# A bidirectional RWKV/mLSTM step with experts: first mixes from neighbour sums and a scaled copy, low-rank products between receptance tiles, an output projection with early weights

### What is the reference?

```python
xpad = jnp.pad(xa, ((0, 0), (1, 1), (0, 0)))
xx = 0.5 * (xpad[:, :-2] + xpad[:, 2:]) - xa
xr, xw, xk, xv, xi, xg = (xa + xx * p['rwkv_mu'][j] for j in range(6))
r = (xr @ p['rwkv_w_r'])
w = -softplus(-(p['rwkv_w0'][d] + tanh(xw @ p['rwkv_w1'][d]) @ p['rwkv_w2'][d])) - 0.5
a = sigmoid(p['rwkv_a0'][d] + (xi @ p['rwkv_a1'][d]) @ p['rwkv_a2'][d])
```

```python
merged = sigmoid(ga) * (ya @ p['rwkv_w_proj']) + sigmoid(gb) * (yb @ p['mlstm_w_proj'])
x = x + gate1 * (merged @ p['w_out'])
h = rmsnorm(x, p['norm2_g']) * (1 + scale2) + shift2     # then the router's logits
```

### What was edited?

Five edits, in three stages.

In the projections, VectorE no longer makes `xx` whole before the first four mixes. ScalarE writes (1 - mu) · x into the mix slot (`keep_part`), VectorE adds the neighbours and then does one operation, mix = neighbours · mu/2 + slot (`first_mix`). The step that turns the neighbour sums into `xx` (`differences`) comes after the four mixes. The second set of low-rank products goes between the receptance tiles, two behind each; the receptance mixes move up into the first set; the load of the gate's weights moves down.

```diff
-    work += [("rank", 1, p, d) for p in range(4) for d in range(2)]
-    work += [("proj", "r", 2, 2 + f) for f in range(4)]
+    for f in range(4):
+        work += [("proj", "r", 2, 2 + f), ("rank", 1, f, 0), ("rank", 1, f, 1)]
-    mixes = {0: [4, 5], 1: [6], 2: [7], 10: [8], 12: [9], 14: [10], 16: [11]}
+    mixes = {0: [4, 5], 1: [6], 2: [7], 4: [8], 5: [9], 7: [10], 8: [11]}
-                if n == at[("proj", "r", 2, 2)]:
+                if n == at[("proj", "k", 3, 6)]:
@@ VectorE
+            def first_mix(k):
+                dve.wait_ge(shift_sum, 2 * k + 3)
+                dve.wait_ge(kept_set, 2 * k + 3)
+                own.did(dve.scalar_tensor_tensor(mix[:, k % 2], xx[:, k], half_w[:, k:k + 1], mix[:, k % 2], ALU.mult, ALU.add))
+                dve.sem_inc(mixed, 1)
...
-            w_rest(0)
             for k in range(4):
-                shifted(k)
-                make_mix(k)
+                neighbours(k)
+                if k == 0:
+                    w_rest(0)
+                first_mix(k)
                 if k >= 1:
                     split_mix(k - 1)
             split_mix(3)
+            dve.wait_ge(mix_own, 4)
+            for k in range(4):
+                differences(k)
@@ ScalarE
+            def keep_part(k):
+                if k >= 2:
+                    act.wait_ge(mix_split, k - 1)
+                    act.wait_ge(mix_hi_set, k - 1)
+                for s, (first, width) in enumerate(STREAMS):
+                    x = xa_col(first)
+                    act.activation(mix[:, k % 2, first:first + width], c.xa[:, k, x:x + width], ACT.Copy, scale=keep_w[:, k:k + 1]).then_inc(kept_set, 1)
+            act.wait_ge(kept_set, 1)
+            keep_part(0)
+            keep_part(1)
             w_high(0)
             for q in range(4):
                 mix_high(q)
+                if q + 2 < 4:
+                    keep_part(q + 2)
```

```diff
-        self.rkn, self.sa = sb("rkn", [P, 2, 3, PIECE]), sb("sa", [P, 2, 2, PIECE])
+        self.slots_b, self.slots_k = (PIECES, UNITS) if alone else (2, 2)
+        self.rkn, self.sa = sb("rkn", [P, self.slots_b, 3, PIECE]), sb("sa", [P, self.slots_k, 2, PIECE])
...
-        if k >= 2:
+        if k >= self.slots_k:
             sp.wait_ge(self.kna_set, k - 1)
...
                     u.a_side(dve, k - 1)
+                    u.edge(dve, k - 1)
...
-                        o.edge(act, j)
...
                     o.a_side(pool, j - 1)
+                    o.edge(pool, j - 1)
```

```diff
+                if n in (9, 12):
+                    half = (n - 9) // 3
+                    sp.dma_start(c.wo[half], io["w_out"][:, :, 512 * half:512 * half + 512]).then_inc(wo_in, 16)
             sp.wait_ge(rows_stored, 16)
+            sp.wait_ge(wo_in, 32)
@@ rows, SP
-            for n, (half, k) in enumerate(slices):
-                if n >= 2:
-                    sp.wait_ge(wo_split, n - 1)
-                sp.dma_start(wo[:, n % 2], io["w_out"][:, k, 512 * half:512 * half + 512]).then_inc(wo_in[n % 2], 16)
...
+            for s in range(2):
+                for r in range(3):
+                    sp.dma_start(rep[:, r, s], c.mod_rows[2 * r + s].partition_broadcast(P)).then_inc(rep_in, 16)
...
+            sp.wait_ge(wo_split, KD)
+            for t in range(3):
+                load_x(t)
@@ rows, PE
             for t in range(TILES + 2):
-                if t >= 2:
-                    logits(t - 2)
                 if t < TILES:
                     project(t)
                 if 1 <= t < TILES + 1:
                     turn(t - 1)
+                if t >= 2:
+                    logits(t - 2)
@@ rows, VectorE
-                if t >= 2:
-                    logit(t - 2)
+                if t >= 3:
+                    logit(t - 3)
```

More of the change, by code:

```diff
@@ L1328, with __init__ @@
 class Operands:
-    def __init__(self, c, ctx, sem, p, tag, exps_in_psum=False):
+    def __init__(self, c, ctx, sem, p, tag, alone=False):
         nc = c.nc
@@ L1345, in __init__ @@
         self.src = sb("src", [P, PIECE])
-        self.rkn_in, self.sa_in = [sem(f"u_rkn_in{i}") for i in range(2)], [sem(f"u_sa_in{i}") for i in range(2)]
+        self.rkn_in, self.sa_in = [sem(f"u_rkn_in{i}") for i in range(self.slots_b)], [sem(f"u_sa_in{i}") for i in range(self.slots_k)]
         (self.cum_set, self.edge_set, self.eneg_set, self.epos_set, self.kd_part, self.kd_set, self.kna_set, self.kn_set,
@@ L1379, in wait_rkn @@
     def wait_rkn(self, engine, b):
-        engine.wait_ge(self.rkn_in[b % 2], 16 * (b // 2 + 1))
+        engine.wait_ge(self.rkn_in[b % self.slots_b], 16 * (b // self.slots_b + 1))
     def wait_sa(self, engine, k):
-        engine.wait_ge(self.sa_in[k % 2], 16 * (k // 2 + 1))
+        engine.wait_ge(self.sa_in[k % self.slots_k], 16 * (k // self.slots_k + 1))
     def sums(self, dve, k):
@@ L1419, in key_part, with edge @@
             act.wait_ge(self.kds_set, k // 2)
-        act.activation(self.kd[:, k % 2], self.sa[:, k % 2, 1], ACT.Identity, bias=self.c.one_less_ka[:, self.p:self.p + 1],
+        act.activation(self.kd[:, k % 2], self.sa[:, k % self.slots_k, 1], ACT.Identity, bias=self.c.one_less_ka[:, self.p:self.p + 1],
                        scale=self.vec("rwkv_k_a")).then_inc(self.kd_part, 1)
-    def edge(self, act, k):
+    def edge(self, engine, k):
         b, d = divmod(k, 2)
         at = 0 if d == 0 else RC - 1
-        act.wait_ge(self.kn_set, b + 1)
-        act.activation(self.out(self.ar, k, 0)[:, :, at], self.chunked(self.kn[:, :])[:, :, at], ACT.Copy).then_inc(self.edge_set, 1)
+        engine.wait_ge(self.kn_set, b + 1)
+        engine.tensor_copy(self.out(self.ar, k, 0)[:, :, at], self.chunked(self.kn[:, :])[:, :, at]).then_inc(self.edge_set, 1)
     def keys(self, pool, k):
@@ L1469, in r_side @@
         engine.wait_ge(self.eneg_set, k + 1)
-        engine.tensor_tensor(self.out(self.ar, k, 1), self.chunked(self.rkn[:, k // 2 % 2, 0]), self.chunked(self.eneg[:, k % 2]), ALU.mult).then_inc(self.r_set, 1)
+        engine.tensor_tensor(self.out(self.ar, k, 1), self.chunked(self.rkn[:, k // 2 % self.slots_b, 0]), self.chunked(self.eneg[:, k % 2]), ALU.mult).then_inc(self.r_set, 1)
     def ends(self, dve, k):
@@ L1608, in phase_d_first @@
         sem = semaphores(nc, ctx, "f0_")
-        u = Operands(c, ctx, sem, 0, "f0_", exps_in_psum=True)
+        u = Operands(c, ctx, sem, 0, "f0_", alone=True)
         px = ctx.enter_context(nc.psum_tensor("f0_px", [P, 512], F32))
@@ L1642, in _ @@
                 u.exps(act, k)
-                u.edge(act, k)
         @block.gpsimd
@@ L2308, in phase_e_rows @@
         junk = ctx.enter_context(nc.psum_tensor("o_junk", [P, D], F32))
-        wo_in, r_in, rep_in = [sem(f"wo_in{i}") for i in range(2)], sem("r_in"), sem("rep_in")
+        r_in, rep_in = sem("r_in"), sem("rep_in")
         wo_hi_set, wo_split, m_hi_set, m_split = (sem(n) for n in ("wo_hi_set", "wo_split", "m_hi_set", "m_split"))
@@ L2439, in _ @@
                 dve.tensor_tensor(xh[:, t % 3], xh[:, t % 3], rep[:, 1, s], ALU.add).then_inc(h2_set, 1)
-                if t >= 2:
-                    logit(t - 2)
-            for t in range(TILES - 2, TILES):
+                if t >= 3:
+                    logit(t - 3)
+            for t in range(TILES - 3, TILES):
                 logit(t)
```

55 lines of the change are left out of this document (26 added, 29 removed).

### Where does the old version spend its time?

How to read it: one execution, slowest core, us unless ns; L and a number is a source line. 1 busy time by engine, 2 the same in 40 slices (tenths; PEclk the granted TensorE clock), 3 DMA queues, 4 the chain that set the end, 5 groups by cost and what they waited for, 6 DMA issues and landing times. The chain is left out here.

```text
span 2456.7 us, 57163 instructions
## 1 busy us (share of the span) xinstructions
PE 2093.6 (85%) x24513; PEld 1805.8 (74%) x24513; DVE 985.5 (40%) x2222; ACT 686.4 (28%) x1653; POOL 431.1 (18%) x526
## 2 busy tenths in 40 slices
PE   8899999988569965989989898795777589999996
PEld 8788888858536845989889797683666468887872
DVE  1566444246754415546545454532323301000106
ACT  2301111246545443434434232201111011111113
POOL 0000000008400005435535221120000000000003
PEclk9999999988868976989989899897878689999998
DMA  5133333314224242121111100335111189999976
GB/s 241 63 109 107 122 111 111 105 36 155 72 86 152 88 156 77 45 54 39 30 57 35 25 4 18 108 116 164 43 52 35 47 348 359 354 357 353 357 259 257
DMA packets 114408, 326.04 MB, mean 133 GB/s; under 512 B 18992, under 2 KB 65680, under 8 KB 102928
## 3 DMA queue, kind: packets, MB, share of 16 engines
q1 hardware_dynamic: 81712, 245.83, 28.4%
q0 software_dynamic: 10800, 41.95, 4.7%
q10 hardware_dynamic: 21680, 35.13, 4.2%
HBM read 256.43 MB, written 66.44 MB: 131 GB/s over the span
## 5 line engine op out<-in xcount | busy, mean ns | idle before, releaser
L2719 PEld LDWEIGHTS f_pab<-f_xt,f_w 128*128 128x128 f32 x2240 | 257.5, 193 | 17.4 <-issue 17.4
L2719 PE MATMUL f_pab<-f_xt,f_w 128*128 128x128 f32 x2240 | 257.8, 276 | 0.8 <-ACT f_xt L2749 0.8
L308 PE MATMUL b_ps<-b_h_hi,b_w_lo 128*128 128x512 f32 (+1 forms) x672 | 239.9, 357 | 8.3 <-DVE b_h_lo L382 8.3
L308 PE MATMUL b_ps<-b_h_lo,b_w_hi 128*128 128x512 f32 (+1 forms) x672 | 239.1, 356 | 0.0
L308 PE MATMUL b_ps<-b_h_hi,b_w_hi 128*128 128x512 f32 (+1 forms) x672 | 238.7, 355 | 0.0
L308 PEld LDWEIGHTS b_ps<-b_h_hi,b_w_lo 128*128 128x128 f32 x672 | 128.3, 191 | 26.0 <-issue 8.5
L1972 DVE TENSOR_TENSOR q_zz<-d_two_i,q_pn 128x128 f32<-128x128 f32 x400 | 100.2, 283 | 107.3 <-PE q_pn L1825 106.5
L308 PEld LDWEIGHTS b_ps<-b_h_hi,b_w_hi 128*128 128x128 f32 x672 | 128.1, 191 | 17.6
L308 PEld LDWEIGHTS b_ps<-b_h_lo,b_w_hi 128*128 128x128 f32 x672 | 128.4, 191 | 17.2
L2734 PE MATMUL f_po<-f_w,f_act 128*128 128x512 f32 x280 | 129.0, 603 | 3.8 <-issue 1.0
L2773 DVE TENSOR_TENSOR f_act<-f_act,f_pab 128x256 f32<-128x256 f32 x35 | 14.8, 421 | 257.8 <-ACT f_act L2754 257.8
(11 more groups left out here) (470 smaller groups left out, 4721.4 us busy)
## 6 DMA issues: line engine op xcount, KB each, us to landing
f_w<-in_w SPq DMA_DIRECT2D x35, 2048.0 KB, 9.6
f_w<-in_w SPq DMA_DIRECT2D x35, 1024.0 KB, 9.9
ys_scratch<-f_out ACTq DMA_DIRECT2D x35, 512.0 KB, 8.9
b_wmod<-in_w_mod ACTq DMA_DIRECT2D x16, 1024.0 KB, 7.1
w_first<-in_w_in SPq DMA_DIRECT2D x14, 1024.0 KB, 4.7
sig_scratch<-b_stage POOLq DMA_DIRECT2D x20, 640.0 KB, 3.2
c_bc<-row_scratch SPq DMA_DIRECT2D x20, 512.0 KB, 3.8
su_scratch<-d_stage SPq DMA_DIRECT2D x16, 640.0 KB, 2.9
```

The lines of the kernel that those rows point to most:

```text
L308: mm = pe.matmul(ps[j % 2][:, n, 0:width], rounded(wt[:, j // 2, k, (j % 2) * P:(j % 2 + 1) * P]), rounded(ht[:, k, first:first + width]), ...
L2719: mm = pe.matmul(pab[:, b, w, f * P:(f + 1) * P], w13[:, b, w, k, f * P:(f + 1) * P], xt[:, b, k], start=(k == 0), stop=(k == KD - 1))
```

### How fast was the old version?

| | us |
|---|---|
| median of 3 runs (lowest, highest) | 2455.93 (2454.99, 2462.97) |
| the profiled execution | 2458.26 |
| its span | 2456.7 |
| PE busy in the span | 2093.6 (85%) |
| DVE, ACT, POOL busy | 985.5, 686.4, 431.1 |
| projections of the RWKV branch, start to end | 665.0 to 908.5 |
| first head pair | 908.5 to 951.4 |
| four scans | 951.4 to 1529.8 |
| merge | 1557.4 to 1673.9 |
| rows | 1673.9 to 1932.9 |

### What happened to the run time?

Change in run time: -5.1%.

The changed kernel takes 2332.66 us (median of 4 runs, 2326.94 to 2335.20) where the kernel before took 2457.32 beside it: a ratio of 0.9486, 95% interval 0.9461 to 0.9511. The forecast was 2342, the range 2320 to 2368.

A forecast was written before the change was run, and what follows sets the result against it. PE, busy 85% of the span, can gain only where it stands or runs at its lower clock. Terms -2 - 5 - 9 - 98 = -114 from 2456.7 give a span of 2343, time 2342 us, range 2320 to 2368.

The forecast's parts named there:

- First mixes: Start of the projections: new making of the first four mixes saves 2 us, bounds -3 and 0.
- Low-rank products: Receptance stage: two products behind each tile, four groups of 11 us instead of 56.4; -5, bounds -12 and +3.
- two dips of the clock: Receptance stage: clock falls behind narrow work in two of four groups, 1.6 us each, adding 3.2.
- First head pair: First head pair: all loads in flight, pieces closer together; -9 us, bounds -11 and -5.
- 5.2 us for a piece: First head pair: a piece, bound by GpSimd or VectorE, takes 5.2 us where pieces were 7.75 apart.
- VectorE and GpSimd work in turn: Rival, first head pair: the engines exclude each other, stage 48.7 us, +6 instead of -9, kernel 2357; chance 0.03.
- Edge in the scans: Scans: thirty four-column copies go from ScalarE to GpSimd; 0 us, bounds -3 and +4.
- Early weights: `w_out` loaded in the merge: first tile of the rows stage ends earlier; -31 us, bounds -34 and -22.
- Logits last: Rows stage: logits behind the next product, so the norm runs beside it; -67 us for the order.
- the 14.6 us a tile: Rows stage: a later tile takes 13.8 to 15.5 us, taken as 14.6 with a dip in half the tiles.
- the good ends of its terms: Rival, whole kernel: more than forecast, all terms at their good ends, 2318 us; chance 0.07.
- the signs named ahead: Across stages: no copy wait, tiles 13.8 to 15.5, first tile 16, key sums 5.2, groups 11, low-rank products 2 us earlier.

The follow-up runs named there:

- rank_behind: Changed kernel with all eight low-rank products of the second set behind the fourth receptance tile instead of two behind each: 2333.0 us, ratio 0.9489.
- combined: Changed kernel with late_mixes' order, first-pair edges on ScalarE, value rows loaded last, ninth tile's logits ahead of tenth's transposes: 2313.7 us, ratio 0.9403.
- late_mixes: Changed kernel with mixes 4 to 11 spread over the low-rank products and the fourth weight's rounding behind the first hidden layer's emptying: 2317.6 us, ratio 0.9434.
- logits_last: Kernel before with only TensorE's and VectorE's order in the rows stage changed (project, turn, logits): 2383.1 us, ratio 0.9702.

### Why was the prediction right?

**First mixes: -2, measured -1.9** (44.3 to 42.4; the other kernels with the part 42.0 to 42.3, those without 43.9 to 44.7). As argued, the work only moved behind the fourth split.

**Low-rank products: -5, measured -11.7.** The frame was right: groups of 11, measured 11.38. The step that failed is the addition to it, 3.2 us for two dips of the clock, 2.5 for the mixes and 1.6 for a cold start. The dips did not come (clock 1.00), and the other two are not to be seen in a first set that moves by 6 us in equal code. The dips were taken from 20 key sums, and pairs of products between two dense tiles did not behave like those; in rank_behind only the last pair fell, behind a wait of 2.83. Even the key sums do not always bring a dip: behind those at 799.5 us in the changed kernel the clock was 0.53 for the next 2.5 us, behind those at 810.3 it was 1.00, and neither had a wait ahead of it.

**First head pair: -9, measured -5.5.** The step that failed is 5.2 us for a piece. In the kernel before VectorE worked 5.2 us on one (918.93 to 924.14), and part of that was free of GpSimd; in the changed kernel two edge copies are added, of which one takes 0.60 us and not 0.15: 5.73, half a us too much in each of three distances, 1.6 in all. Without the copies a piece still takes 5.50 (above), so 5.2 was not reached in any run. Most of the other 1.9 is the second piece: the sum let all loads be in flight, but SP issues the value rows ahead of the third unit's decay, and the first distance, 7.48 before, became 7.73 where the sum had it fall by 1.3. In combined, with the copies on ScalarE and the value rows last, the stage is 34.1, which is the forecast (-8.9), but by luck in part: its pieces take 5.50 and not 5.2, and the second one waits for no transfer at all, where the sum took only a part of that wait away.

That VectorE and GpSimd work in turn (48.7) fell: 37.5. In the rows above, the copy that starts beside a GpSimd instruction ends with it (911.60 and 911.58), and the scan takes 1.21 against 0.68 alone; the product of 0.40 us runs beside GpSimd unhindered. The first two read their operands from SBUF, the third reads one from PSUM, where this stage keeps the exponentials; no run moves them, so that this is the reason is not tested alone. The Trainium skill (SBUF — State Buffer, the section on two separate sides) limits its rule in just this way, to copies in a two-port mode and instructions with two SBUF inputs; the traces agree with that, and the rival had spread it over all of VectorE's work.

**Edge in the scans: 0.** The scans took 570 to 578 us in six profiles with the edge on ScalarE and 571 to 580 in eight with it on GpSimd. The -4.7 between the first two profiles is within that spread and is not credited to the change; no run has this part alone.

**Early weights: -31, measured -28.8 alone** and -30.8 as what they add to the order (107.4 less 76.6). The second half of the first product is read 16.5 us after the stage's start (forecast 16). The merge lost nothing (125.2 before, 124.8 now).

**Logits last: -67, measured -76.6 alone.** The mechanism is the forecast's; its size was off in one place, the 14.6 us a tile, which allowed a dip of the clock in every other tile. There was none: 13.57, seven times 1.03 less, and an end of 17.4 us instead of 19.

**The sum.** -1.9 - 11.7 - 5.5 - 107.4 = -126.5 against -114; the medians are 124.7 apart. The errors come from two sources: allowances for the clock, the mixes and the end that were not needed (16 in all, the most of it for the clock), and a first pair taken 3.5 too good. They have opposite signs, so a little of the closeness of the total, 9 us, is luck. One slip of the working changed nothing: the good ends of its terms (3, 12, 11, 3 and 107) give 2320, not 2318. Of the signs named ahead, no wait for the copy, the early first tile, groups of 11, products 2 us earlier and the unhurt merge all came; tiles were just under their range, key sums above theirs.

### What carries over to other kernels?

When an engine with its own list waits for an answer to something it has just produced, look for independent work later in the same list: moving the logits behind the next product gave 77 us of its stage alone, of which 32 are shorter busy time (184.7 to 152.8), because the pauses had also brought TensorE to its lower clock (logits of 3.60 us behind a wait of 5.77, 1.86 without one). After each such move read who waits next; the ninth tile's logits and the emptying behind two mixes were both held by the order of an engine that has time to spare. And judge small edits by their own stage over several profiles, since equal code moved by 6 to 10 us elsewhere.

### What had not been expected of the hardware

- Narrow work between dense products need not cost the clock. Transposes and logits (2.9 us of every 13.57) and pairs of low-rank products (4.04 of 11.38) left it at 1.00; the same products ran slowly after a wait, of 2.83 us in rank_behind and 3.48 in late_mixes. This does not hold for all narrow work: 20 key sums of two columns brought it down without a wait in the earlier trace rows, and in the changed kernel only behind some of them.
- A set of narrow products that starts after a long idle time has no fixed length: 32.8 to 39.4 us in the four kernels with equal code there, and in six us of its second half (from 727.3 and 727.2) the clock is 1.00 in the shortest (before) and 0.50 in the longest (logits_last).
- A copy of four columns on VectorE takes 0.60 us beside a GpSimd instruction and 0.16 alone, and a scan of 256 columns 1.21 and 0.68.
